# Issuing every second weight piece from ScalarE's queue in a hybrid decoder layer

## The diff under test

From the first piece of the third gated chunk on (piece 160), SyncE issues the even pieces alone. ScalarE issues the odd ones on its own queue: when it has issued the conversion of a piece, it waits for the buffer of the piece 22 further on and issues that piece's load, if that is an odd one. The buffers, the order of use and the bytes are the same.

```diff
+SHARED = SLOT_OF["g2", 0]
+ISSUE = 22
@@ SyncE
             def load_weights(n):
+                if n >= SHARED and n % 2:
+                    return
                 for what, count in before[n]:
                     sp.wait_ge(counter[what], count)
@@ ScalarE
+            def load_odd(n):
+                if SHARED <= n < len(STREAM) and n % 2:
+                    for what, count in before[n]:
+                        act.wait_ge(counter[what], count)
+                    chunk, j = STREAM[n]
+                    act.dma_start(raws[at_of[n]][:].rearrange("p k c -> p (k c)"), late_arrays[chunk][j]).then_inc(w_in[n % FLIGHT], 16)
@@ ScalarE, in ahead(n)
                     act.activation(hi_of[piece][:], raws[at_of[piece]][:], ACT.Copy).then_inc(hi_ok, 1)
                     split[0] += 1
+                    load_odd(piece + ISSUE)
```

More of the change, by code:

```diff
@@ L901, in _ @@
             split = [0]
+            late_arrays = {f"down{n}": w_down[n] for n in range(CH)}
+            late_arrays |= {f"g{f}": w_ffn[2 * f] for f in range(FCH)} | {f"u{f}": w_ffn[2 * f + 1] for f in range(FCH)}
+            def load_odd(n):
[4 more added lines that the diff above has]
+                    act.dma_start(raws[at_of[n]][:].rearrange("p k c -> p (k c)"), late_arrays[chunk][j]).then_inc(w_in[n % FLIGHT], 16)
             def ahead(n):
```

## The computation

```python
hn = _rmsnorm(x, n2g)
x = x + (jax.nn.silu(hn @ wg) * (hn @ wu)) @ wd      # D_MODEL 2048, D_FF 5632
y = _rmsnorm(x, final_norm_g)
```

## Where the time went without the edit

| what | value |
|---|---|
| time, median of 3 runs | 740.16 us (739.5 to 740.78) |
| the profiled execution's own time | 745.27 us |
| its span, slowest core (core 1) | 743.7 us; the cores 736.0 to 743.7 us |
| TensorE busy (matmul) | 696.1 us, 94% |
| VectorE busy | 565.5 us, 76%; L1212 392 times, mean 1221 ns |
| ScalarE busy | 476.8 us, 64%; L910 392 times, mean 1055 ns |
| DMA | 214.69 MB, mean 289 GB/s; SyncE's queue q1 87.9% of 16 engines' span, ScalarE's queue q10 0.9% |
| issue to landing, median | w_ffn pieces 19.0 us, w_down pieces 19.2 us, w_out pieces 8.9 us |

### One profiled run, no edit

One profiled execution on the slowest core, in us unless ns is written; L12 is line 12 of the kernel. 1 busy time (PEld: TensorE's weight loads), 2 busy tenths in 40 slices (PEclk: granted clock), 3 DMA queues, 4 the chain that ended last, 5 costly groups with the idle time before them and its releaser, 6 DMA issues.

```text
span 743.7 us, 11866 instructions; the slowest of 8 cores (736.0 to 743.7 us)
## 1 busy us (share of the span) xinstructions
PE 696.1 (94%) x3212; PEld 447.1 (60%) x3212; DVE 565.5 (76%) x672; ACT 476.8 (64%) x558; POOL 37.3 (5%) x81
## 2 busy tenths in 40 slices
PE   5899999989999999998999999889899869999985
PEld 2577777646788876555666666545555436566553
DVE  2585454687968787988999878788888778877784
ACT  2475544773554766778877777677766767666663
POOL 0007200000012300000000000000000000000000
PEclk7999999999999999999999999999999989999998
DMA  8979662685997899999999999999999999999991
GB/s 228 321 224 304 197 187 60 204 275 170 285 335 233 272 329 345 291 319 332 317 341 328 326 338 320 338 324 329 340 318 334 331 328 337 321 335 332 329 318 46
DMA packets 62861, 214.69 MB, mean 289 GB/s; under 512 B 6878, under 2 KB 10334, under 8 KB 62723
## 3 DMA queue, kind: packets, MB, share of 16 engines
q1 hardware_dynamic: 61626, 212.06, 87.9%
q10 hardware_dynamic: 1172, 1.88, 0.9%
HBM read 212.71 MB, written 1.20 MB: 288 GB/s over the span
## 4 chain that ended last, share of the span: by engine, by line
PE 58%; SPq 15%; DMA 11%; DVE 6%; issue 5%; ACT 3%; ACTq 0%; DVEq 0%
SPq L404 15%; PE ps L494 13%; PE ps L495 12%; PE ps L496 12%; DMA raw<-w_ffn 8%; PE ps L469 4%; DVE wlo L1212 3%; DMA raw<-w_down 3%; PE ps L560 3%; PE ps L562 2%; PE ps L561 2%; ACT whi L910 2%; PE ps L545 1%; PE ps L775 1%; PE ps L777 1%
## 5 line engine op out<-in xcount | busy, mean ns | idle before, releaser
L1212 DVE TENSOR_TENSOR wlo<-raw,whi 128x1024 fp32r<-128x1024 f32 x392 | 464.1, 1221 | 96.8 <-ACT whi L910 87.5
L910 ACT ACTIVATE whi<-raw 128x1024 fp32r<-128x1024 f32 x392 | 401.6, 1055 | 126.1 <-DMA raw<-w_ffn 51.9
L494 PE MATMUL ps<-whi,xn2hi 128*72 128x512 f32 x352 | 139.7, 397 | 12.9 <-DVE wlo L1212 12.4
L495 PE MATMUL ps<-whi,xn2lo 128*72 128x512 f32 x352 | 138.5, 394 | 0.0
L496 PE MATMUL ps<-wlo,xn2hi 128*72 128x512 f32 x352 | 138.5, 393 | 0.0
L494 PEld LDWEIGHTS ps<-whi,xn2hi 128*72 128x72 f32 x352 | 49.8, 141 | 55.7 <-issue 28.5
L494 PE MATMUL ps<-whi,hhi 128*72 128x512 f32 x176 | 71.3, 405 | 10.5 <-DVE wlo L1212 10.4
L495 PE MATMUL ps<-whi,hlo 128*72 128x512 f32 x176 | 70.8, 402 | 0.0
L496 PE MATMUL ps<-wlo,hhi 128*72 128x512 f32 x176 | 70.6, 401 | 0.0
L494 PE MATMUL ps<-whi,xohi 128*72 128x512 f32 (+1 forms) x144 | 59.2, 411 | 10.4 <-DVE wlo L1212 10.3
L496 PEld LDWEIGHTS ps<-wlo,xn2hi 128*72 128x72 f32 x352 | 49.7, 141 | 31.6
(11 more groups left out here) (326 smaller groups left out, 718.5 us busy)
## 6 DMA issues: line engine op xcount, KB each, us to landing
raw<-w_ffn SPq DMA_DIRECT2D x176, 512.0 KB, 19.0
raw<-w_down SPq DMA_DIRECT2D x88, 512.0 KB, 19.2
raw<-w_mix SPq DMA_DIRECT2D x48, 512.0 KB, 9.9
raw<-w_conv SPq DMA_DIRECT2D x48, 512.0 KB, 5.7
raw<-w_out SPq DMA_DIRECT2D x32, 512.0 KB, 8.9
xr<-x_slots SPq DMA_DIRECT2D x3, 1024.0 KB, 12.4
vraw<-w_kvg SPq DMA_DIRECT2D x4, 272.0 KB, 13.0
xr<-x_slots SPq DMA_DIRECT2D x2, 512.0 KB, 12.5
```

The costliest lines, as they stand in the source:

```text
L494: pe.matmul(out, hi(k), whi[:, kk, c], start=k == 0, stop=False)
L495: pe.matmul(out, lo(k), whi[:, kk, c], start=False, stop=False)
L910: act.activation(hi_of[piece][:], raws[at_of[piece]][:], ACT.Copy).then_inc(hi_ok, 1)
L1212: tt(los[j][:], raws[j][:], hi_of[piece][:].bitcast(F32), ALU.subtract).then_inc(lo_ok, 1)
```

## Forecast, written ahead of the run

The prediction took the weight transfers to bound the kernel from 400 to 700 us. Its terms, 0 from the transfers, 0 to +3 us from issues and the end, less some evening-out of stalls, gave 741 us, range 733 to 751.

## On the chip

The kernel now needs 7.9% more time.

The changed kernel takes 800.64 us against 740.16 us, a ratio of 1.0795 with a 95% interval of 1.0766 to 1.0824: 59 us slower by the ratio. (The ratio leaves out two executions in which one die ran at a lower clock.) The predicted 741 us, with a range to 751, missed it far.

The account below looks back on a forecast made before the run.

Parts of the forecast that it names:

- at most 17 us: Over 14.5 chunks, if no ScalarE issue hid: 1.2 us per 16 pieces, some 17 us; a tenth, 2 us, was taken.
- ScalarE held at its issues by buffers that TensorE has not yet freed: Strongest way to a larger loss, at ScalarE's issues; no size given; slower as a whole had chance 0.40.
- The engines were never short of work, so more depth has no idle time to fill: DMA engines, 330 to 700 us: the queue waited only 9.2 us for free buffers, so more pieces in flight gain nothing.
- 0 from the transfers: Pieces from the third gated chunk on: 232 x 1.59 = 369 us of transfers, bytes left alone, so no change.
- most of each issue would hide under a conversion: ScalarE's 116 added issues: most of each was expected to lie under a conversion of 1.06 us.
- the 1.08 us that were the worst case: ScalarE's issues, priced at SyncE's length: 8 x 1.08 = 8.6 us per 16 pieces if nothing hid.
- The bound named, the transfers: From 400 to 700 us: DMA engines' share 1.00 at 329 to 330 GB/s, 1.59 us a piece.
- The 1.2 us that the sum put at the end: At the end the last two pieces may land together, leaving one more conversion by VectorE, 1.2 us.

## Looking back

### Why the prediction was wrong

The prediction held that the transfers bound the second half, that a second queue leaves their rate alone, that ScalarE's extra issues mostly hide, and that the sum is 741 us. The kernel took 800.64 us, 59 us more than before. The main cause is a circle of waits in the down chunks (pieces 304 to 391, the last of the 392 pieces of 512 KB; the gated chunks, gate and up, come before them). A raw buffer, into which a piece is loaded, is taken again after 25 pieces up to piece 343 and after 23 from piece 344 on. ScalarE issues 22 ahead. What is left between the two, 3 pieces and then 1, is called the slack here: at a slack of one piece ScalarE must, after every second conversion, wait until TensorE has used the piece converted just before. With ScalarE's issues stopped at piece 343 the kernel took 750.5 us, so 48 to 50 of the lost us belong to its last 24 issues.

- **The step that failed: ScalarE's cost was priced by the length of its issues, not by what each issue has to wait for.** The prediction set at most 17 us for them and took a tenth of it. It named "ScalarE held at its issues by buffers that TensorE has not yet freed" as the strongest way to a larger loss, and gave it no time: no sum of it counts how many pieces lie between two uses of a buffer. The list `before` in the code has them: 25, then 23, against a lead of 22. One piece of slack puts ScalarE's conversion, VectorE's subtraction and TensorE's products one behind the other: 0.33 + 1.07 + 1.24 + 1.6 us and the gaps, 4.68 us for two pieces, which is 2.34 us against 1.59. With the waits alone on ScalarE, and every load issued by SyncE, the kernel took 778.71 us against 741.09: the wait makes most of the loss, without a second queue. With the same one-piece slack in the gated chunks (24 ahead, up to piece 343) it took 922.98 us against 744.05.

- **The loss falls fast with slack.** The lead is how many pieces ahead ScalarE issues. In the down chunks, on core 0, from the table load ahead of them to the last squares:

| lead, slack in the down chunks | down chunks, us | kernel, ratio to before |
|---|---|---|
| none, SyncE issues all (before) | 128.7 | 1 |
| 22 (the change), slack 1 | 177.0 | 1.0795 |
| 21, slack 2 | 142.9 | 1.0335 |
| 20, slack 3 | 131.0 | 1.0172 |
| 12, slack 11 | 129.4 | 1.0051 |

- **"The engines were never short of work, so more depth has no idle time to fill" held, and "0 from the transfers" did not.** From 400 to 600 us the rate was 329 to 332 GB/s after, and 329 to 330 before. This is as the Trainium skill has it in "DMA: Bandwidth & Descriptors", section "Issuing engines are not separate DMA queues": queues of different engines run on the same 16 DMA engines and interleave. But the rate is not the whole: the order counts. The odd pieces, issued 22 ahead, landed after 17.0 us and lay unused, while even ones took 33.9 us. At 580 us the same 166.35 MB had been moved and 7 pieces fewer converted on core 0. This is the part of the loss, 10 us, that is left when ScalarE's issues stop at piece 343, and a lead of 12 brings it down to 3.8 us. ScalarE's waits are not its cause: with the waits alone and one queue, 300.4 pieces had been converted at 580 us on the mean of the eight cores, against 299.5 before and 294.5 with the issues up to piece 343. That early odd pieces are its cause rests on these counts and on the effect of the lead; an ordering of early pieces on a single queue wasn't tried, and what the last 3.8 us are stays open.

- **That most of each issue would hide under a conversion was right where ScalarE had slack and wrong in the circle.** With a lead of 12 all 116 issues together with everything else that two queues bring cost 3.8 us. An issue of ScalarE took 0.33 us, less than the 1.08 us that were the worst case. In the circle it adds its full length: a turn is 4.31 us with the waits alone and 4.68 us with the issue.

- **The bound named, the transfers, was that of the gated chunks alone.** In the down chunks TensorE is the limit before the change, busy in all of the time from 640 to 720 us on core 0: the core takes 128.7 us for them, and 128.6 us when they begin 9 us later (ScalarE issuing up to piece 343). So what is lost ahead of them is not made good behind, although the last weight then lands a little earlier. The 1.2 us that the sum put at the end, for two last pieces that land together, played no part: with the change the weights had all landed by 760 us, well before the last squares at 788.79 us.

### What to carry to other kernels

Before an engine that converts data is made to issue loads as well, count for every issue how many pieces lie between the one just handled and the one whose release it waits for, in every stage, also where the ring of buffers shrinks. Here three pieces of slack cost 2.3 us in the down chunks, two cost 14.2 us, and one made the three engines work one behind the other and cost 48.3 us. Waits in order belong on a queue that has nothing else to do. And where one stream is split over two queues, compare how many pieces each has issued with how many it has in flight. Here a lead of 22 left about half of ScalarE's pieces landed and unused, and cost 10 us; a lead of 12 cost 3.8 us. The likely reason is that bytes which nobody can use yet are moved at the cost of those that are wanted.

### What the runs showed of the hardware

- A queue with half as many pieces in flight kept up with the other. With the change, from 440 to 590 us on core 0, SyncE's and ScalarE's queues moved 24.85 MB each, with about 11 and 5 pieces in flight, so a piece of SyncE's took 33.9 us and one of ScalarE's 17.0 us; one queue alone had taken 19.

```profile
q1 hardware_dynamic: 6827, 24.85, 52.4%
q10 hardware_dynamic: 6826, 24.85, 47.8%
```

By the Trainium skill, "DMA: Bandwidth & Descriptors", section "Queues, rings and completion order", each DMA engine goes round the queues that have work, packet by packet. The equal bytes agree with it but don't prove it, since this kernel uses even and odd pieces in turn and so asks the same of both queues.

- Issuing 512 KB occupied ScalarE's queue for 0.33 us each time. On SyncE's queue, in the kernel before, 16 issues in a row took 17.33 us (from 294.94 us on), 1.08 us each.
